# Depthwise convolutions as packed matrix products over shifted DMA copies, in a hybrid decoder trunk kernel

## What was changed

- Convolution B: 16 DMA copies a layer write `rep_b`, which holds, for each group of 32 channels, four shifted copies on 4 x 32 partitions. Each head then takes 4 products of 128 rows by 32 columns, which write four different groups of 32 output partitions. The old sample states are copied into the last 8 columns by ScalarE. The diagonal matrices and ScalarE's 16 instructions for them are gone.
- Convolution A: taps 0 to 11 are made the same way, by 16 DMA copies to `rep_a` and 24 products; VectorE does taps 12 to 23 ahead of group 2's copies, then adds the products' result and does taps 24 to 28 ahead of the q copy, and the last 2 taps during the exponentials.
- Order on TensorE: the whole of group 2, with the folding of the gate weights inside, then convolution B, then the 12 taps of A. On ScalarE, GELU comes ahead of convolution B's SiLU, with one more table load.
- The scores wait for the masked rows, no longer for the exponentials. The gate rows lie in a tile of 128 partitions, and their broadcast contracts over 128 rows, not 4.
- The load of the sample states `Cs` (2 MB) is issued once convolution B's products are done; the 16 copies of `rep_a` and 8 of `rep_b` are issued by SyncE ahead of unit 9 of the layer, the other 8 by ScalarE.

```diff
@@ -40,7 +40,7 @@
-RA, RB, RC, RN = 34, 31, 40, 5
+RA, RB, RC, RN = 34, 3, 40, 5
...
@@ -123,9 +123,13 @@
-TAPS = (0, 26, 31)
+QUADS, QW = 4, 32
+REPS = QUADS * QUADS
+PACKED = 3
+WA, WB = 30 + T, 3 + T
+TAPS = (4 * PACKED, 24, 29, 31)
 ROUND, ROWS = (3, 3, 2), 72
-PRM_DMAS, MIX_DMAS, STORES = 5, 4, 7
+PRM_DMAS, MIX_DMAS, STORES, PADS = 6, 6, 7, 10
 
 
...
@@ -191,19 +198,22 @@
...
         with ExitStack() as early:
-            diag = sb("diag", [P, 16, P], where=early)
+            rep_a = sb("rep_a", [P, QUADS, 2 * WA], where=early)
...
-        rows = sb("rows", [H, 7, T], where=mix)
+        rows = sb("rows", [P, 7, T], where=mix)
...
@@ -406,8 +416,25 @@
-                for dst, src in ((wq[:, :, :, :], a["w_heads"][l]), (wt, a["w_turned"][l]), (wg[:, :, :], a["w_gates"][l]), (wr[:, :, :, :], a["w_blocks"][l])):
+                for dst, src in ((wq[:, :, :, :], a["w_heads"][l]), (wt, a["w_turned"][l]), (wg[:, :, :], a["w_gates"][l]), (wr[:, :, :, :], a["w_blocks"][l]),
+                                 (conv_b_w[:, :, :, :], a["conv_b"][l]), (conv_a_w[:, :, :, :, :], a["conv_a"][l])):
                     sp.dma_start(dst, src).then_inc(S["mix_w"], 16)
+
+            def shifted_a(l):
+
+                sp.wait_ge(S["apad_done"], l + 1)
+                flat = apad[:, :, :].rearrange("p i t -> p (i t)")
+                for g in range(QUADS):
+                    for j in range(QUADS):
+                        sp.dma_start(rep_a[QW * j:QW * (j + 1), g, 0:2 * WA - 3], flat[QW * g:QW * (g + 1), j:j + 2 * WA - 3]).then_inc(S["rep_a"], 16)
+
+            def shifted_b(l):
+
+                sp.wait_ge(free[1], freed(20 * l + 1))
+                flat = xbp[:, :, :].rearrange("p i t -> p (i t)")
+                for g in range(2):
+                    for j in range(QUADS):
+                        sp.dma_start(rep_b[QW * j:QW * (j + 1), g, 0:H * WB - 3], flat[QW * g:QW * (g + 1), j:j + H * WB - 3]).then_inc(S["rep_b"], 16)
 
 
...
@@ -423,6 +450,10 @@
+                for l in range(DEPTH):
+                    if u == FIRST_UNIT[20 * l] + 9:
+                        shifted_a(l)
+                        shifted_b(l)
...
@@ -565,19 +596,11 @@
-            def conv(b, i, weights, src, state):
-
-                o = bank(b + i, T)
-                pe.matmul(o, diag[:, weights + 3, :], src[:, i, 3:3 + T], start=True, stop=False)
-                for j in range(3):
-                    pe.matmul(o[:, 0:TP], diag[:, weights + j, :], src[:, i, j:j + TP], start=False, stop=False)
-                    last = pe.matmul(o[:, TP:T], diag[:, weights + j, :], state[:, j, :], start=False, stop=(j == 2))
-                return last
-
             def fold_gates(l, part):
...
@@ -590,15 +613,25 @@
-                pe.wait_ge(free[1], freed(20 * l + 1))
-                pe.wait_ge(S["diag_b"], l + 1)
+                pe.wait_ge(S["rep_b"], 16 * REPS * (l + 1))
+                pe.wait_ge(S["gw_done"], 2 * l + 1)
                 for i in range(H):
                     if i == 3:
-                        pe.wait_ge(S["gw_done"], l + 1)
-                    last = conv(4, i, 4 * i, xbp, B_(l, 7, i, 24).rearrange("p (b k) -> p k b", k=3))
-                    if i < 2:
-                        fold_gates(l, i)
+                        pe.wait_ge(S["gw_done"], 2 * (l + 1))
+                    for g in range(QUADS):
+                        last = pe.matmul(ps[QW * g:QW * (g + 1), 4 + i, 0:T], conv_b_w[:, g, i, :], rep_b[:, g, WB * i:WB * i + T], start=True, stop=True)
                 last.then_inc(S["cb_ps"], 1)
+
+            def conv_a(l):
+
+                pe.wait_ge(S["rep_a"], 16 * REPS * (l + 1))
+                pe.wait_ge(S["gg_in"], l + 1)
+                for i in range(2):
+                    for m in range(PACKED):
+                        for g in range(QUADS):
+                            last = pe.matmul(ps[QW * g:QW * (g + 1), 2, TP * i:TP * (i + 1)], conv_a_w[:, i, m, g, :],
+                                             rep_a[:, g, WA * i + 4 * m:WA * i + 4 * m + TP], start=(m == 0), stop=(m == PACKED - 1))
+                last.then_inc(S["conv_a_ps"], 1)
 
             def mixer_gates(l):
...
@@ -613,6 +646,8 @@
+                    if h == 2:
+                        pe.wait_ge(S["conv_a_done"], 4 * l + 2)
...
@@ -635,11 +670,11 @@
-                    pe.matmul(bank(h, T), ident[0:H, h:h + 1].to_broadcast([H, P]), rows[:, 4, :], start=True, stop=True)
+                    pe.matmul(bank(h, T), ident[:, h:h + 1].to_broadcast([P, P]), rows[:, 4, :], start=True, stop=True)
                 for j, (t0, n) in enumerate(TILES):
                     for r, row in enumerate((5, 3, 4) if j == 2 else (5, 3)):
                         c = COLS0 + (2 * j + r) * H
-                        last = pe.transpose(ps[0:n, 3, c:c + H], rows[:, row, t0:t0 + n], ident[0:H, 0:H])
+                        last = pe.transpose(ps[0:n, 3, c:c + H], rows[0:H, row, t0:t0 + n], ident[0:H, 0:H])
                 last.then_inc(S["R_ps"], 1)
...
@@ -671,7 +706,7 @@
-                pe.wait_ge(S["E_done"], l + 1)
+                pe.wait_ge(S["R_dve"], 3 * (l + 1))
                 pe.wait_ge(S["dec_done"], l + 1)
...
@@ -800,8 +835,12 @@
+                fold_gates(l, 0)
+                group(20 * l + 2, nhi, nlo, (1,), (0, 1))
+                fold_gates(l, 1)
+                group(20 * l + 2, nhi, nlo, (1,), (2, 3))
                 conv_b(l)
-                group(20 * l + 2, nhi, nlo, (1,))
+                conv_a(l)
                 mixers(l)
                 if l == 0:
...
@@ -1060,39 +1099,41 @@
                 wk = wg[:, :, :].rearrange("p (h j) g -> p h j g", j=3)[:, :, 1, :]
                 act.activation(wk, wk, ACT.Copy, scale=float(P) ** -0.5).then_inc(S["wk_scaled"], 1)
                 hi(U + 5)
-                if l == 0:
-                    act.wait_ge(S["prm_in"], 16 * PRM_DMAS)
-                else:
-                    act.wait_ge(used, FIRST_UNIT[20])
-                for i in range(H):
-                    for j in range(CB):
-                        last = act.activation(diag[:, 4 * i + j, :], ident[:, :], ACT.Copy, scale=B_(l, j, i))
-                last.then_inc(S["diag_b"], 1)
+                act.wait_ge(free[1], freed(20 * l + 1))
+                flat = xbp[:, :, :].rearrange("p i t -> p (i t)")
+                for g in range(2, QUADS):
+                    for j in range(QUADS):
+                        act.dma_start(rep_b[QW * j:QW * (j + 1), g, 0:H * WB - 3], flat[QW * g:QW * (g + 1), j:j + H * WB - 3]).then_inc(S["rep_b"], 16)
                 hi(U + 6)
                 hi(U + 7)
                 if l == 0:
+                    act.wait_ge(S["prm_in"], 16 * PRM_DMAS)
                     act.wait_ge(S["const_done"], 3)
+                act.wait_ge(S["rep_b"], 16 * REPS * (l + 1))
+                samples = rep_b[0:3 * QW, :, :].rearrange("p g (i t) -> p g i t", i=H)[:, :, :, TP:T]
+                act.activation(samples, old_b[0:3 * QW, l, :, :].rearrange("p (g i) b -> p g i b", g=QUADS), ACT.Copy).then_inc(S["gw_done"], 1)
                 act.wait_ge(S["fold_ps"], l + 1)
                 act.activation(gw[:, :, :, 0:H], ps[:, 7, FOLD0:FOLD0 + 4 * H * H].rearrange("p (c g x) -> p c g x", c=2 * H, g=2),
                                ACT.Copy).then_inc(S["gw_done"], 1)
-                act.wait_ge(S["cb_ps"], l + 1)
-                for i in range(H):
-                    last = act.activation(cb[:, i, :], bank(4 + i, T), ACT.Silu, bias=B_(l, 4, i))
-                last.then_inc(S["cb_done"], 1)
                 act.preload_act_table(ACT.Gelu_apprx_tanh)
                 act.wait_ge(S["gg_in"], l + 1)
                 act.activation(gg[:, :, :], gg[:, :, :], ACT.Gelu_apprx_tanh).then_inc(S["gg_done"], 1)
+                act.preload_act_table(ACT.Silu)
+                act.wait_ge(S["cb_ps"], l + 1)
+                for i in range(H):
+                    last = act.activation(cb[:, i, :], bank(4 + i, T), ACT.Silu, bias=B_(l, 0, i))
...
@@ -1546,8 +1587,8 @@
-                            if j == 0:
-                                step(dve.tensor_scalar(ac[:, i, 0:TP], apad[:, i, 0:TP], A_(l, 0, i), A_(l, 31, i), ALU.mult, ALU.add))
+                            if j == TAPS[0]:
+                                step(dve.tensor_scalar(ac[:, i, 0:TP], apad[:, i, j:j + TP], A_(l, j, i), A_(l, 31, i), ALU.mult, ALU.add))
...
@@ -1562,10 +1603,16 @@
                 conv_c(l).then_inc(S["xcv_done"], 1)
+                dve.wait_ge(S["conv_a_ps"], l + 1)
+                settle()
+                packed = ps[:, 2, :].rearrange("p (i t) -> p i t", i=2)
+                dve.tensor_tensor(ac[:, :, 0:TP], ac[:, :, 0:TP], packed, ALU.add).then_inc(S["conv_a_done"], 1)
+                dve.wait_ge(S["conv_a_done"], 4 * l + 2)
+                conv_a_taps(1)
                 dve.wait_ge(S["q_ps"], l + 1)
                 dve.tensor_copy(qT[:, :, :], ps[:, 0:4, 0:T]).then_inc(S["q_out"], 1)
 
...
@@ -1596,7 +1643,7 @@
```

(86 more changed lines are left out.)

## The program it belongs to

```python
u = h @ p['w_in'][l]
xa, ga, xb, zb, xc, gc = jnp.split(u, SPLITS, axis=-1)
a = xa * jax.nn.sigmoid(ga)
a, new_buf_a = causal_dwconv(a, buf_a, p['conv_a_w'][l], p['conv_a_b'][l])      # width 31, 256 channels
a_out = jax.nn.silu(group_layernorm(a, p['ln_a_g'][l], p['ln_a_b'][l], G_A))
cb, new_buf_b = causal_dwconv(xb, buf_b, p['conv_b_w'][l], p['conv_b_b'][l])    # width 4, 512 channels
cb = jax.nn.silu(cb)
q = headwise(cb, p['w_q'][l]);  k = headwise(cb, p['w_k'][l]) * (DH_B ** -0.5);  v = headwise(xb, p['w_v'][l])
qkv = jnp.concatenate([q, k, v], axis=-1).reshape(bn, L, 3 * W_B)
ig = (qkv @ p['w_ig'][l] + p['b_ig'][l]).astype(f32)
lf = jax.nn.log_sigmoid((qkv @ p['w_fg'][l] + p['b_fg'][l]).astype(f32))
hb, C1, n1, m1 = mlstm_chunkwise(q, k, v, ig, lf, C0, n0, m0)                   # scores, exponentials, values
xcv, new_buf_c = causal_dwconv(xc, buf_c, p['conv_c_w'][l], p['conv_c_b'][l])   # width 4, then RG-LRU
y = jnp.concatenate([a_out, b_out, c_out], axis=-1) @ p['w_out'][l]
```

## The kernel as it stood

| | before |
|---|---|
| time, median of 3 runs (lowest to highest) | 876.41 us (874.44 to 877.95) |
| the profiled execution: its time | 871.66 us |
| its span in the trace | 869.9 us |
| PE / PEld / DVE / ACT busy in the span | 847.4 / 758.0 / 703.7 / 568.8 us |
| granted TensorE clock, mean | 0.997 of full |
| DMA: bytes, mean rate | 240.74 MB, 277 GB/s |
| chain that ended last, by engine | PE 84%, DVE 10%, ACT 4%, issue 2% |
| 31 to 48 us: PE / DVE / ACT busy, DMA share | 17.00 / 16.30 / 10.18 us, 0.85 |
| 48 to 61 us, the same | 13.00 / 12.96 / 5.30 us, 0.19 |
| 61 to 81 us, the same | 18.02 / 18.01 / 17.18 us, 0.05 |
| 81 to 107 us, the same | 24.14 / 25.25 / 23.25 us, 0.22 |

### Its profile

One profiled execution on the slowest core, in us unless ns is written; L12 is line 12 of the kernel. 1 busy time (PEld: TensorE's weight loads), 2 busy tenths in 40 slices (PEclk: granted clock), 3 DMA queues, 4 the chain that ended last, 5 costly groups with the idle time before them and its releaser, 6 DMA issues.

```text
span 869.9 us, 14115 instructions
## 1 busy us (share of the span) xinstructions
PE 847.4 (97%) x5418; PEld 758.0 (87%) x5418; DVE 703.7 (81%) x901; ACT 568.8 (65%) x673; POOL 47.7 (5%) x99
## 2 busy tenths in 40 slices
PE   9999999999999999999999999999999999999995
PEld 8987899999999999978887888888787888888783
DVE  6999978655565438999979888888888989888888
ACT  7648876443343337469937778776867777876863
POOL 2000104000000001010102000000000000000031
PEclk9999999999999999999999999999999999999998
DMA  9920248996365548510466899999999999999981
GB/s 352 418 86 2 110 146 319 421 420 251 116 222 187 194 162 298 216 51 1 160 257 227 339 361 418 409 393 375 381 401 333 417 351 400 362 389 379 375 306 68
DMA packets 40009, 240.74 MB, mean 277 GB/s; under 512 B 5033, under 2 KB 5385, under 8 KB 19329
## 3 DMA queue, kind: packets, MB, share of 16 engines
q1 hardware_dynamic: 32864, 209.09, 62.4%
q0 software_dynamic: 5936, 27.19, 8.2%
q10 hardware_dynamic: 1152, 3.69, 1.1%
HBM read 215.01 MB, written 25.51 MB: 276 GB/s over the span
## 4 chain that ended last, share of the span: by engine, by line
PE 84%; DVE 10%; ACT 4%; issue 2%; POOL 0%; DVEq 0%; ACTq 0%; POOLq 0%
PE ps L532 11%; PE ps L533 10%; PE ps L534 10%; PE ps L865 9%; PE ps L866 9%; PE ps L867 9%; PE ps L881 4%; PE ps L880 4%; PE ps L879 4%; PE ps L573 1%; DVE low L343 1%; PE ps L887 1%; DVE xtok L1957 1%; PE ps L546 1%; PE ps L609 1%
## 5 line engine op out<-in xcount | busy, mean ns | idle before, releaser
L1754 DVE TENSOR_TENSOR elow<-raw,whi 128x2048 fp32r<-128x2048 f32 (+1 forms) x126 | 261.7, 2108 | 29.9 <-ACT whi L1251 29.3
L1251 ACT ACTIVATE whi<-raw 128x2048 fp32r<-128x2048 f32 (+1 forms) x144 | 250.4, 1781 | 44.5 <-PE ps L881 18.8
L994 ACT ACTIVATE whi<-raw 128x2048 fp32r<-128x2048 f32 (+1 forms) x58 | 105.7, 1825 | 111.5 <-PE ps L534 111.5
L343 DVE TENSOR_TENSOR low<-raw,whi 128x2048 fp32r<-128x2048 f32 (+2 forms) x66 | 131.5, 1994 | 42.7 <-ACT whi L994 42.7
L532 PE MATMUL ps<-nhi,whi 128*128 128x264 f32 x528 | 151.7, 287 | 1.3 <-DVE Cs L1723 0.7
L533 PE MATMUL ps<-nlo,whi 128*128 128x264 f32 x528 | 150.2, 285 | 0.0
L534 PE MATMUL ps<-nhi,low 128*128 128x264 f32 x528 | 149.7, 284 | 0.0
L865 PE MATMUL ps<-whi,ehi 128*128 128x512 f32 (+1 forms) x384 | 146.5, 381 | 0.8 <-DVE low L1754 0.3
L867 PE MATMUL ps<-whi,elo 128*128 128x512 f32 (+1 forms) x384 | 144.3, 376 | 0.0
L866 PE MATMUL ps<-elow,ehi 128*128 128x512 f32 (+1 forms) x336 | 126.2, 375 | 0.0
L532 PEld LDWEIGHTS ps<-nhi,whi 128*128 128x128 f32 x528 | 99.5, 188 | 2.5 <-DVE Cs L1723 1.2
(11 more groups left out here) (411 smaller groups left out, 1442.2 us busy)
## 6 DMA issues: line engine op xcount, KB each, us to landing
raw<-in_w_experts SPq DMA_DIRECT2D x104, 1024.0 KB, 7.1
raw<-in_w_dense SPq DMA_DIRECT2D x53, 1024.0 KB, 5.2
raw<-in_w_experts SPq DMA_DIRECT2D x32, 768.0 KB, 7.1
xs<-zero POOLq DMA_DIRECT2D x5, 2560.0 KB, 33.9
Cs<-in_state_c POOLq DMA_DIRECT2D x2, 2064.0 KB, 11.5
out_new_s<-Cs POOLq DMA_DIRECT2D x2, 2064.0 KB, 9.1
raw<-in_w_dense SPq DMA_DIRECT2D x8, 512.0 KB, 3.3
raw<-in_w_experts SPq DMA_DIRECT2D x8, 512.0 KB, 6.7
```

The lines of the kernel that those rows point to most:

```text
L343: return engine.tensor_tensor(low[:, u % NRAW, part], raw[:, u % NRAW, part], whi[:, u % NHI, part].bitcast(F32), ALU.subtract)
L994: act.activation(whi[:, u % NHI, 0:n], raw[:, u % NRAW, 0:n], ACT.Copy).then_inc(hi_done, 1)
L1251: act.activation(high_slot(odd, c)[:, 0:kt * w], raw[:, c % NRAW, 0:kt * w], ACT.Copy).then_inc(hi_done, 1)
L1754: dve.tensor_tensor(low_slot(it, odd, c)[:, part], raw[:, c % NRAW, part], high_slot(odd, c)[:, part].bitcast(F32), ALU.subtract).then_inc ...
```

## On the chip

Change in run time: -0.24%.

The changed kernel takes 873.64 us (median of 20 runs, 871.13 to 876.07), the one before 875.5 us (20 runs, 874.28 to 878.52): ratio 0.9976, 95% interval 0.9966 to 0.9986. It is faster by about 2 us, not by the 9 us that were forecast (876.41 less 867.5), though still inside the stated range. The two profiled executions differ the other way (872.79 against 871.66 us), because the one before was faster than each of its 20 timed runs; the traces are therefore used for where stages stand, the medians for how much.

The account below looks back on a forecast made before the run. The path was taken to run through TensorE until the gate products, then ScalarE, then VectorE from about 81 us; 5.5 us a layer, 11 in all, less 2 for late copies, gave 867.5 us, range 860.5 to 875.

Parts of the forecast that it names:

- 11 us of gain: Both layers together: 5.5 us a layer, about 5 from earlier gate products and 0.5 from the scores.
- 2 us for copies that land late: Shifted copies for the convolutions, 3.4 MB a layer: 2 us taken off the 11 us gain.
- Gain without the copies: TensorE up to the gate products: B near 50 us, gates start near 52.5 instead of 57.6, about 5 us earlier.
- Scaling the cost of products into separate groups of 32 output partitions: Convolutions on TensorE: scaled by columns from 32 products in 1.93 us, B's 16 take about 2 us, A's 24 about 3.
- an unlikely case with a start at 45 us: Copies start behind queued weights, need 15 us; B at 60 not 48 us, each layer loses 6: 888 us; slower: 0.08.
- B's output 2.5 us behind the end of B's products: ScalarE after convolution B, ending near 50 us: GELU, extra table load (1.3 us) and SiLU put B's output at 52.5.
- Scores ahead of the exponentials: Scores no longer wait for ScalarE's exponentials: at most 2 us more saved, counted as 0.5 us a layer.

## Afterwards

### Why the prediction was wrong: the copies were charged 2 us and cost 9 to 10

The forecast was 867.5 us, from 11 us of gain less 2 us for copies that land late, in a range of 860.5 to 875. The measured 873.64 us lie in the range, with the right sign, but the gain of 1.9 us is a fifth of the 9 that were forecast.

**The main cause.** The changed kernel gives most of its gain back because convolution B's products wait for their shifted copies. Without any copies, the same kernel took 864.37 us; with all copies issued but nobody waiting for them, 863.51; as it is, 873.64. That is a wait of 9 to 10 us in the two layers together, where the forecast charged 2. And it is A's copies that make B's late: with the 16 copies for convolution A taken away and those for B kept and awaited, it took 863.62 us.

**Gain without the copies: right.** The forecast said that group 2 would end near 48 us, that B's products would take about 2 us and A's 3, and that the products for the mLSTM's gates would start at 52.5 us in place of 57.6: with 0.5 us for the scores 5.5 us a layer, 11 in all. Without copies B's products started at 47.7 us and took 1.99 us, A's took 2.77, the gate products started at 52.2 us, and the kernel was 11.1 us faster than 875.5. The gates made up all of it: in the traces those of layer 1 started 11 us earlier than before. Scaling the cost of products into separate groups of 32 output partitions from an existing group of narrow ones (32 products over 129 columns in 1.93 us) was sound. The Trainium skill, "TensorEngine Tiling (Array Packing)", section "Theoretical Speedup", puts the speedup of tiles of 32 at up to 4 times; the trace agrees, since 16 products of 264 columns took 1.99 us together, where four full ones of the same length (those for k in the kernel before) took 1.97:

```profile
63.14 1.97 PE L620 MATMUL ps<-cb,wq 128*128 128x264 f32 x8
```

**Cost of the copies: the step that failed.** The term "2 us for copies that land late" was mis-sized: it measured 9 to 10. I had the size of the copies and a time for all of them (3.4 MB, 15 us), but used them only in an unlikely case with a start at 45 us, and worked out no landing for the likely one. From the first issue at 31.2 us and the drained weight loads near 37 us, 3.4 MB at the measured 220 GB/s take 15.5 us: 52.5 us. The last copy of B landed at 52.7 us, where TensorE wanted it by 48.4. What the forecast lacked was that the 1.2 MB for convolution A, ready first and issued first, count against B. That its 15 us fit was luck: they came from one store out of 2 MB over all 128 partitions in 9.1 us, and copies inside the chip over 128 partitions ran at 324 GB/s, not 220.

**Bytes and their form, not the issues.** The chain of waits shows 24 issues in a row on SyncE, 0.59 to 1.12 us each, from 31.2 to 49.4 us, and suggests that the number of copies is the trouble. Three runs say otherwise; the changed kernel stands at 873.64 us. In the first and the third the packed products keep their size but read the inputs of the convolutions themselves. Half the bytes in as many copies: 863.3 us. A's copies moved to GpSimd's queue, so that SyncE issues 8 and not 24: 873.5 us, no better, with B's last copy issued 4.8 us earlier and landed 1.5 us later. Part of that is not the copies': SyncE then also issued the next weight loads 5.4 us earlier, and they moved some 0.6 MB ahead of that landing, an estimated 2.6 us; without them B would have landed near 51.6 us, still too late. All the bytes in as many copies, but from and to all 128 partitions: 865.57 us. Copies of 32 rows to 32 rows moved 215 to 233 GB/s with fully busy DMA engines; copies over 128 partitions 324. The Trainium skill, "SBUF — State Buffer", section "Door 1: The DMA port swizzle", says that partitions 0 to 31, and 0 to 63 just as well, reach only 8 of the 16 ports, with about 218 GB/s as the ceiling. The 215 to 233 GB/s here lie near it; that the ports are the reason is not shown, as no run separates them from the length of a row. The issues longer than 0.64 us were themselves a sign of full queues: with half the bytes 22 of 24 stayed at 0.58 to 0.64. "DMA: Bandwidth & Descriptors", section "Issuing engines are not separate DMA queues" of the Trainium skill, says that issuing from more engines saves only the time of issuing; the run with GpSimd agrees: 873.5 us against 873.64. Issuing B's copies ahead of A's, which asks for neither fewer bytes nor fewer issues, was not run.

**What the late copies drag along.** In layer 0 TensorE stood still for 4.85 us ahead of B, its granted clock fell to 0.50, and B's 16 products took 3.75 us; in layer 1, with 3.36 us of idle time, the clock stayed at 1.00 and they took 1.99. On ScalarE the copy of the old sample states stands ahead of GELU and its two table loads, so that in layer 1 5.3 us of work follow the landing one after the other. The forecast put B's output 2.5 us behind the end of B's products. Without copies it was 2.4 us (49.7 to 52.1), as GELU and SiLU's table then ran beside the products. In layer 0, A's products then hold the gates for another 1.3 us (SiLU done at 58.7, gates at 60.0).

**Conv weights in the queue: overlooked, small.** The two new weight tensors (0.66 MB a layer) join the loads that ScalarE awaits before it scales the gate weights. It did so at 31.3 us in place of 29.7, and VectorE began to write B's input at 35.5 in place of 34.0 us. The kernel without copies had this delay too (about 1 us) and still met the forecast, so it does not decide the result.

**Scores ahead of the exponentials: smaller than forecast.** I counted 0.5 us a layer. The score products no longer stand behind the exponentials: they and VectorE's multiplication ended 2.2 us after the last exponential, and 3.6 before. But VectorE then waits 0.64 us for the sample products on ScalarE and 0.58 us more for the square roots of the norm behind convolution A, so that by the head normalisation 0.25 us (layer 0) and 0.17 us (layer 1) of it were left. I did not run this part by itself.

**What stays open.** The two traces put the changed kernel 1.1 us behind, the medians 1.9 us ahead. The 1.4 us that layer 1 gains and the 2.4 that layer 0 loses come from one execution each; in how many executions TensorE's clock falls in layer 0, and how much of the 1.9 us that makes, the runs do not show. The clock fell elsewhere too: from 81 to 107 us it reads 0.93 in the trace of the changed kernel and 1.00 in that of the one before. Over the 20 timed executions of the changed kernel the mean granted clock went from 0.994 (871.13 us) to 0.988 (874.47 to 876.07 us).

### What to carry to other kernels

Data that is copied inside the chip to save TensorE work has a deadline: sum all bytes that are issued ahead of it, divide by the rate that this shape of copy reaches (here about 220 GB/s for 32 rows to 32 rows), start from the moment when the queued loads are through, and compare with the moment when TensorE comes free. Copies that are ready first are not free when others behind them have the earlier deadline. A chain of long issues in the trace doesn't yet say that their number is the limit: look at the DMA share and GB/s in the same stretch, and take away bytes and issues separately.

### What the hardware showed that was not expected

- Copies between groups of 32 partitions ran at about 220 GB/s with the DMA share near 1, loads from memory at 413 in the same kernel, copies over 128 partitions at 324.
- An issue on SyncE or ScalarE took 0.59 us at least for a copy of 32 rows, and 0.60 for one of 128 rows; with full queues it took up to 1.12 us.
- GpSimd issued its 16 copies in 8.0 us, 0.50 us each.
- After 4.85 us of idle time on TensorE the granted clock read 0.50 for the next 3.8 us, and the same 16 products took 3.75 us in place of 1.99. After 3.36 us of idle time in layer 1 it read 1.00.
- 16 products of 128 rows by 32 columns over 264 columns, into four different groups of 32 output partitions, took 1.99 us at full clock, as long as 4 full ones.
